# A static instruction plan for a hybrid decoder layer: two more weight slots, later tables, later signals, a split last tile

### Which function is being tuned?

```python
def reference(x, ...):                                   # x: (8, 2048, 1024) float32, one row per core
    h = rmsnorm(x, norm_mix_pre)
    q, k, v, u = split(h @ w_in, 512)                    # 1024 -> 4 x 512
    q, k = rope(q), rope(k)                              # 8 heads x 64
    # MoBA: a query sees its own block of 256 keys (causal inside it) and the 3 fully past
    # blocks with the largest q . mean(k over block); fewer than 3 past blocks: all of them
    y_attn = moba_attention(q, k, v)
    # causal means over 2, 4, 8, 16 tokens minus the token, a 128x128 map per group, bias, scale
    y_pool = pool_mixer(u, w_pool, b_pool, pool_scale)
    x = x + rmsnorm(concat(y_attn, y_pool) @ w_out, norm_mix_post)
    h = rmsnorm(x, norm_ffn_pre)
    a = causal_depthwise_conv3(h @ w_up) + conv_b        # 1024 -> 2 x 2816
    f = (silu(a[..., :2816]) * a[..., 2816:]) @ w_down
    return x + rmsnorm(f, norm_ffn_post)
```

### What was edited?

- Scheduler: signals that come from GpSimd are planned 0.4 us later, signals from other engines to TensorE 0.15 us later by default (transposes of prepared tiles 0.8 us, of `sec1` tiles 1.0 us); a few costs and DMA rates are altered.
- Start: a one-element exponential runs first on ScalarE. The identity and triangle table goes behind the first x tile on the same queue. All four norms of group 0 are recorded before its transposes. Six staging slots instead of four take the weight chunks, the two new ones in the space of x tiles 0 to 3.
- Groups 0 and 1 of attention contract over 64 rows without mask and indicator; all four indicator loads stand behind the q and k of group 1, the mask table and the pool tables behind the second x group, and two memsets are gone.
- `sec1` tiles and up-projection units each wait for the one before; units 4 to 7 and the first four SiLUs also for the last exponential. The squares of `sec1` write their unused result elsewhere.
- The last token tile squares and scales its two 512-column halves apart, and adds and stores them apart.

The diff, cut to its core:

```diff
+    SLACK = {"pool": 0.4}
...
-                return occ + 0.06, occ + 0.14
+                return occ + 0.1, occ + 0.2
...
-    def op(self, eng, fn, rd=(), wr=(), wp=(), deps=(), n=512, kind=None):
+    def op(self, eng, fn, rd=(), wr=(), wp=(), deps=(), n=512, kind=None, slack=None):
         raw = self._collect(eng, rd, wr, wp, deps)
         alts = {eng: (fn,) + self.cost(eng, n, kind)}
-        o = dict(kind="op", sig=False, seq=0, alts=alts)
+        o = dict(kind="op", sig=False, seq=0, alts=alts, slack=0.15 if slack is None else slack)
         return self._add(o, raw, rd, wr, wp)
...
-                rate = self.CAST if o["cast"] else self.RATE
+                rate = self.CAST if o["cast"] else self.RATE * (0.7 if t < 3.0 else 1.0)
...
-                    line[e] = max(line[e], t + 1.2) + o["nbytes"] / (rate * (0.6 if busy else 1.0))
+                    line[e] = max(line[e], t + (1.2 if t > 3.0 else 3.0)) + o["nbytes"] / (rate * (0.6 if busy else 1.0))
...
+                    lat += self.SLACK.get(e, 0.0) + (u["slack"] if ue == "pe" and e != "pe" else 0.0)
...
-        wst = [f32v(a, 2048).rearrange("p (c n) -> p c n", c=8) for a in (aKT + 2048, aKT + 4096, aKT + 6144, aQT + 2048)]
+        wst = [f32v(a, 2048).rearrange("p (c n) -> p c n", c=8) for a in (aKT + 2048, aKT + 4096, aKT + 6144, aQT + 2048, aXS, aXS + 2048)]
...
-        dma("act", "cst", [(cstf, idtri_d.rearrange("p a n -> p (a n)"))], wr=[buf("top8")], nbytes=131072)
-        op("dve", lambda e: e.tensor_copy(out=MEM[:, aCS:aCS + 128].bitcast(BF16), in_=cstf), rd=[buf("top8")], wr=[buf("cst")],
-           n=256)
         op("pool", lambda e: e.memset(mhalf, -0.5), wr=[buf("mhalf")], n=1, kind="set")
-        op("dve", lambda e: e.memset(MEM[64:72, aQT:aQT + 2048], 0.0), wr=[buf("QTm0")], n=1950)
+        op("act", lambda e: e.activation(out=sm[:, 145:146], in_=mhalf, func=AF.Exp), rd=[buf("mhalf")], wr=[buf("tl")], n=1)
...
+        wslot = [0, 1, 2, 3, 4, 5, 0, 1]
+        wst_al = {}
+
         def load_w(n):
             kind, i = WCH[n]
             src = w_qk_d[i] if kind == "qk" else w_vu_d[i]
-            dma("sp", "ws%d" % (n % 4), [(wst[n % 4], src)], wr=[buf("ws%d" % (n % 4))], nbytes=1048576)
+            k = wslot[n]
+            dma("sp", "ws%d" % k, [(wst[k], src)], wr=[buf("ws%d" % k)], deps=wst_al.get(n, ()), nbytes=1048576)
 
         def cast_w(n):
             kind, i = WCH[n]
-            st_, sb = wst[n % 4], buf("ws%d" % (n % 4))
+            st_, sb = wst[wslot[n]], buf("ws%d" % wslot[n])
...
         for tt in range(4):
             first_x(tt)
-            if tt == 1:
-                dma("sp", "c0", [(gcol, gcol_d)], wr=[buf("gcol")], nbytes=4096)
+            if tt == 0:
+                dma("sp", "cst", [(cstf, idtri_d.rearrange("p a n -> p (a n)"))], wr=[buf("top8")], nbytes=131072)
+        op("dve", lambda e: e.tensor_copy(out=MEM[:, aCS:aCS + 128].bitcast(BF16), in_=cstf), rd=[buf("top8")], wr=[buf("cst")],
+           n=256)
+        dma("sp", "c0", [(gcol, gcol_d)], wr=[buf("gcol")], nbytes=4096)
         load_w(0)
+        load_w(1)
         dma("sp", "rp0", [(rpt[0], rope_d[0])], wr=[buf("rp0")])
-        for n in range(1, 4):
+        dma("sp", "c1", [(colp, colp_d), (hm, hm_d)], wr=[buf("c1")], nbytes=8000)
+        for n in range(2, 4):
...
-            transposes(tt, xb, hT_b[tt], xi)
-
-        def transposes(tt, xb, dst_b, xi):
+            return lambda: transposes(tt, xb, hT_b[tt], xi, 0.0 if tt < 4 else 0.8)
+
+        def transposes(tt, xb, dst_b, xi, slack):
             u = Use(rest[0])
             for c in range(8):
-                op("pe", lambda e, c=c: e.transpose(out=bkh[u.ids[0]][:, c * 128:(c + 1) * 128],
+                tr = op("pe", lambda e, c=c: e.transpose(out=bkh[u.ids[0]][:, c * 128:(c + 1) * 128],
                                                     in_=xn[xi][:, c * 128:(c + 1) * 128], identity=ident),
-                   rd=[xb, buf("cst")], n=128, **W(c == 0, u.b[0]))
+                   rd=[xb, buf("cst")], n=128, slack=slack, **W(c == 0, u.b[0]))
+
             def src():
                 return bkh[u.ids[0]].rearrange("p (c n) -> p c n", c=8)
 
             dst = HY[:, :, tt * 128:(tt + 1) * 128]
             sc.either(dict(act=lambda e: e.copy(out=dst, in_=src()), dve=lambda e: e.tensor_copy(out=dst, in_=src())),
                       1024, dict(dve="x2"), rd=u.b, wr=[dst_b])
+            return tr
...
+            nr = 64 if G < 2 else 72
             its = [(h, kt) for h in range(H) for kt in range(nkt)]
             N = len(its)
             qu = [Use(QKB) for _ in its]
@@ -720,10 +731,10 @@
                 nd = kt - 4 * G
                 c0 = max(0, nd) * 128
                 u = qu[n]
-                op("pe", lambda e: e.matmul(bk[u.ids[0]][:, c0:512], lhsT=KT[kt // 4][0:72, h, (kt % 4) * 128:(kt % 4) * 128 + 128],
-                                            rhs=QT[G % 2][0:72, h, c0:512], start=True, stop=(nd < 0)),
-                   rd=[buf("KT%d_%d" % (kt // 4, h // 4)), buf("QT%d_%d" % (G % 2, h // 4)), buf("QTm%d" % (G % 2)),
-                       buf("KTind%d" % (kt // 4))], wr=u.b, n=512 - c0)
+                op("pe", lambda e: e.matmul(bk[u.ids[0]][:, c0:512], lhsT=KT[kt // 4][0:nr, h, (kt % 4) * 128:(kt % 4) * 128 + 128],
+                                            rhs=QT[G % 2][0:nr, h, c0:512], start=True, stop=(nd < 0)),
+                   rd=[buf("KT%d_%d" % (kt // 4, h // 4)), buf("QT%d_%d" % (G % 2, h // 4))] + (
+                       [buf("QTm%d" % (G % 2)), buf("KTind%d" % (kt // 4))] if G > 1 else []), wr=u.b, n=512 - c0)
...
+        last_sec = []
+
         def sec1(tt):
             G, s, u = tt // 4, tt % 4, Use(HIP if tt < 12 else ALLP)
             load_x(tt)
             for dh in range(2):
                 for c in range(8):
-                    op("pe", lambda e, c=c, dh=dh: e.matmul(
+                    mm = op("pe", lambda e, c=c, dh=dh: e.matmul(
                         ps(u)[:, dh * 512:(dh + 1) * 512], lhsT=HY[:, c, tt * 128:(tt + 1) * 128],
                         rhs=w_out_sb[:, c, dh * 512:(dh + 1) * 512], start=(c == 0), stop=(c == 7)),
-                       rd=[yT_b[G], buf("w_out%d" % dh)], **W(c == 0, u.b[dh]))
+                       rd=[yT_b[G], buf("w_out%d" % dh)], deps=last_sec if c == 0 else (), **W(c == 0, u.b[dh]))
+            last_sec[:] = [mm]
...
-            op("act", lambda e: e.activation(out=xn[tt % 2], in_=ps(u)[:, :], func=AF.Square, accum_out=sq[1][:, tt:tt + 1]),
-               rd=u.b, wr=[xb, buf("sq1_%d" % tt)], n=1024, kind="acc")
+            op("act", lambda e: e.activation(out=n1a[tt % 2], in_=ps(u)[:, :], func=AF.Square, accum_out=sq[1][:, tt:tt + 1]),
+               rd=u.b, wr=[nb, buf("sq1_%d" % tt)], n=1024, kind="acc")
...
-            transposes(tt, xb, hT2_b[tt], tt % 2)
+            transposes(tt, xb, hT2_b[tt], tt % 2, 1.0)
...
-            halo_al = union(["c1"])
+            halo_al = union(["mk"])
+            unit = []
...
+                               deps=unit + (last_exp if 4 <= u < 8 else []) if c == tb == 0 else (),
                                **W(c == 0, pr.b[tb]))
                             first = first or mm
+                    unit = [mm]
...
-                       n=1024, kind="sb")
+                       deps=last_exp if n < 4 else (), n=1024, kind="sb")
...
+        def last_tile(p, s):
+            nb = [buf("n1b%d" % (i + 2)) for i in range(2)]
+            for i in range(2):
+                nb[i].r = buf("n1b%d" % i).all()
+            n1, acc = n1b[1], [sq[1][:, 0:1], sq[1][:, 1:2]]
+            part = rv[1][:, 0:1]
+            for hf in range(2):
+                cs = slice(hf * 512, hf * 512 + 512)
+                op("act", lambda e, cs=cs, hf=hf: e.activation(out=n1b[0][:, cs], in_=ps(p)[:, cs], func=AF.Square,
+                                                               accum_out=acc[hf]),
+                   rd=[p.b[hf]], wr=[buf("sqx%d" % hf)], deps=buf("n1b0").all(), n=512, kind="acc")
+                op("dve", lambda e, cs=cs: e.tensor_tensor(out=n1[:, cs], in0=ps(p)[:, cs], in1=g_fpost[:, cs], op=ALU.mult),
+                   rd=[p.b[hf], buf("g3")], wr=[nb[hf]], deps=buf("n1b1").all(), n=512)
+            op("pool", lambda e: e.tensor_scalar(out=part, in0=acc[0], scalar1=1.0 / D, scalar2=EPS, op0=ALU.mult, op1=ALU.add),
+               rd=[buf("sqx0")], wr=[buf("part")], kind="one")
+            op("pool", lambda e: e.tensor_scalar(out=rv[1][:, 1:2], in0=acc[1], scalar1=1.0 / D, scalar2=part, op0=ALU.mult,
+                                                 op1=ALU.add), rd=[buf("sqx1"), buf("part")], wr=[buf("rvx")], kind="one")
+            op("pool", lambda e: e.tensor_tensor(out=rs[1][:, 0:1], in0=rv[1][:, 1:2], in1=mhalf, op=ALU.pow),
+               rd=[buf("rvx"), buf("mhalf")], wr=[buf("rsx")], kind="pow")
+            for hf in range(2):
+                cs = slice(hf * 512, hf * 512 + 512)
```

(52 more changed lines are left out.)

### Where does the old version spend its time?

How to read it: one execution, slowest core, us unless ns; L and a number is a source line. 1 busy time by engine, 2 the same in 40 slices (tenths; PEclk the granted TensorE clock), 3 DMA queues, 4 the chain that set the end, 5 groups by cost and what they waited for, 6 DMA issues and landing times.

```text
span 851.7 us, 13517 instructions; the slowest of 8 cores (846.2 to 851.7 us)
## 1 busy us (share of the span) xinstructions
PE 794.2 (93%) x4148; PEld 377.2 (44%) x4148; DVE 530.1 (62%) x737; ACT 419.0 (49%) x673; POOL 285.2 (33%) x311
## 2 busy tenths in 40 slices
PE   1879899999999999899989999999999999999995
PEld 1465355444444444334434444444444444444442
DVE  4879867856555565747777777305287777772322
ACT  4456377277687778764545444201144444442111
POOL 1452302303215454325556545401134444331000
PEclk9999999999999999989999999999999999999998
DMA  8993203111754443318667666705444444101221
GB/s 259 297 246 100 85 4 112 39 53 39 119 109 118 146 124 125 128 43 163 138 128 151 119 112 111 125 0 198 149 111 79 80 77 75 26 1 50 98 96 53
DMA packets 31429, 91.24 MB, mean 107 GB/s; under 512 B 4480, under 2 KB 10368, under 8 KB 30336
## 3 DMA queue, kind: packets, MB, share of 16 engines
q0 software_dynamic: 13216, 32.77, 22.9%
q1 hardware_dynamic: 18000, 57.49, 20.5%
q10 hardware_dynamic: 144, 0.13, 0.1%
HBM read 100.99 MB, written 16.78 MB: 138 GB/s over the span
## 4 chain that ended last, share of the span: by engine, by line
PE 80%; DVE 7%; issue 4%; DMA 4%; ACT 3%; POOL 2%; SPq 0%; POOLq 0%; DVEq 0%; ACTq 0%
PE ps L822 32%; PE ps L876 18%; PE ps L740 7%; PE ps L723 6%; PE ps L775 6%; PE ps L665 4%; PE ps L574 4%; PE ps L558 2%; DMA MEM<-blkind 2%; DVE MEM L792 1%; DMA MEM<-x 1%; PE ps L728 1%; DMA MEM<-MEM 1%; ACT MEM L830 1%; DVE MEM L580 1%
## 5 line engine op out<-in xcount | busy, mean ns | idle before, releaser
L822 PE MATMUL ps<-MEM 128*128 128x512 bf16 x1408 | 310.5, 380 | 1.3 <-DVE MEM L840 1.3
L822 PEld LDWEIGHTS ps<-MEM 128*128 128x128 bf16 x1408 | 137.6, 98 | 166.5 <-issue 4.2
L737 ACT ACTIVATE MEM<-ps 128x512 bf16<-128x512 f32 (+1 forms) x320 | 159.4, 537 | 71.9 <-PE ps L723 29.6
L830 ACT ACTIVATE MEM<-ps,MEM 128x1024 f32<-128x1024 f32 x88 | 105.9, 1204 | 138.3 <-PE ps L822 130.8
L876 PE MATMUL ps<-MEM 128*128 128x512 bf16 x704 | 152.4, 379 | 0.1
L856 POOL TENSOR_TENSOR MEM<-MEM 128x1024 bf16<-128x1024 f32 x44 | 106.3, 2417 | 122.4 <-DVE MEM L843 81.2
L833 DVE SCALAR_TENSOR_TENSOR MEM<-ps,MEM 128x1023 f32<-128x1023 f32 x88 | 112.8, 1282 | 51.5 <-ACT MEM L830 51.4
L836 DVE SCALAR_TENSOR_TENSOR MEM<-ps,MEM 128x1022 f32<-128x1022 f32 x88 | 112.7, 1281 | 9.2
L740 PE MATMUL ps<-MEM 128*128 128x512 bf16 (+1 forms) x320 | 109.9, 352 | 5.3 <-ACT MEM L737 3.3
L723 PE MATMUL ps<-MEM 72*128 72x512 bf16 (+1 forms) x320 | 110.4, 353 | 3.1 <-DMA MEM<-blkind 1.9
L876 PEld LDWEIGHTS ps<-MEM 128*128 128x128 bf16 x704 | 68.8, 98 | 83.4 <-issue 0.6
(11 more groups left out here) (79 smaller groups left out, 716.1 us busy)
## 6 DMA issues: line engine op xcount, KB each, us to landing
MEM<-w_up_r POOLq DMA_DIRECT2D x44, 512.0 KB, 5.3
MEM<-x SPq DMA_DIRECT2D x32, 512.0 KB, 4.5
x1s<-MEM SPq DMA_DIRECT2D x16, 512.0 KB, 2.9
MEM<-x1s SPq DMA_DIRECT2D x16, 512.0 KB, 3.6
out<-MEM SPq DMA_DIRECT2D x16, 512.0 KB, 2.6
MEM<-w_down POOLq DMA_DIRECT2D x22, 256.0 KB, 6.2
MEM<-w_qk SPq DMA_DIRECT2D x4, 1024.0 KB, 16.6
MEM<-w_vu SPq DMA_DIRECT2D x4, 1024.0 KB, 7.6
```

The lines of the kernel that those rows point to most:

```text
L737: op("act", lambda e, c0=c0, u=u, p=p: e.activation(out=PT[p][:, c0:512], in_=bk[u.ids[0]][:, c0:512], func=AF.Exp, scale=SCALE), rd=u.b, ...
L822: mm = op("pe", lambda e, c=c, half=half, pr=pr, ws=ws, tb=tb: e.matmul(bk[pr.ids[tb]], lhsT=wu[ws][:, c, half * 128:(half + 1) * 128], rh ...
L830: op("act", lambda e, pr=pr, ch=ch, ts=ts: e.activation(out=tA[ts], in_=ps(pr)[:, :], func=AF.Identity, scale=cwb[:, ch, 2:3], bias=cwb[:, ...
```

### What were the times without the change?

| What | Value |
|---|---|
| Median time, 3 runs | 852.98 us |
| Time of the profiled execution, its span on the slowest core | 853.33 us, 851.7 us |
| TensorE busy | 794.2 us (93%) |
| VectorE, ScalarE, GpSimd busy | 530.1, 419.0, 285.2 us |
| Chain that ended last, largest shares | TensorE 80%, VectorE 7%, issue 4%, DMA 4% |
| DMA rate in the second and third of 40 slices (21 to 64 us) | 297 and 246 GB/s |
| Last matmul ends, last VectorE pass begins | 842.43 us, 846.22 us |

### What was expected?

TensorE was taken to set the time, busy 794.2 of 851.7 us, leaving 57 us of idle time to win from. Gains of 4 + 7 + 1.8 = 12.8 us off 852.98 gave 840 us, range 831 to 849.

### Faster or slower?

Run time stayed within half a per cent, up by 0.42%.

The changed kernel takes 856.59 us (855.26 to 857.87) beside 852.98 us for the kernel before: 1.0042 times as long, 95% interval 1.0026 to 1.0059. It is slower by about 3.6 us, where 12.8 us less had been forecast. In some executions (two of seven of the kernel before, run again beside the experiments, and one of four with 64 rows in it) the cores of one die showed a lower clock and the time was 950 to 970 us; every comparison here leaves these out.

The account below looks back on a forecast made before the run.

Parts of the forecast that it names:

- Taking indicator and mask out of the first two groups: Loading phase: heads start some microseconds earlier and the next x tiles land earlier; counted within the 4 us.
- The loading phase: Before and into the first attention group: indicator and mask left out, tables moved behind x; 4 us counted.
- The attention phase: Planning late signals later and SiLU behind the last exponential address 13.5 us of TensorE waits and slow clock; 7 counted.
- The 7.3 us of waits for the second norm: Attention phase: transposes on TensorE wait 7.3 us for the second norm, part of the 13.5 us addressed.
- The rival that was named: End of attention: up-projection waits for the last exponential, TensorE lacks filler, two 6.2 us waits, near 860 us; slower 0.05.
- The tail: Behind the last matmul: halves shorten the square by about 0.5 us and leave one VectorE pass; 1.8 us off the end.

### Why was the prediction wrong?

The main cause: in attention groups 0 and 1 the change contracts the scores over 64 rows instead of 72, and every change between a 64-row and a 128-row matmul costs TensorE 0.10 us. With this alone put into the kernel before, and the order of every engine unchanged, the time rose to 1.018 times (1.0143 to 1.0218), the spans from 847.5 to 862.5 us. With 72 rows put back into the changed kernel, the added rows filled with zeros (which shifts its plan a little), it took 846.27 us, 0.9908 times the kernel before, where the changed kernel takes 1.0042 times. The Trainium skill, TensorEngine Tiling (Array Packing), Key Properties, says that "Changing tiling mode (not just tile) drains the TensorE". The same page of the Trainium skill, Available Configurations, lists 64 by 128 as a configuration apart from 128 by 128. The traces agree in that every change costs time, and put 0.10 us on it, which the page doesn't give; that the 64-row matmuls here run in that other mode is inferred, since no trace names the mode.

Point by point:

- Taking indicator and mask out of the first two groups was counted as a pure gain, a wait less. This step failed. The prediction looked at what the 8 rows cost to load, and put the cost of what the matmul becomes without them at nothing. 72 rows behave like 128 (0.22 us from start to start, mixed or not); 64 rows are another form, and the score matmuls are for the most part interleaved one by one with those of 128 rows. 186 changes of about 0.10 us make 18.5 us on each core. Group 1 gave back nearly all of its part when the 72 rows returned (62.7 us from its first score matmul to its last with 64 rows, 51.4 with 72); group 0 only 3.1 us (39.1 and 36.0), in a stretch where VectorE is busy 28 of the 30 us from 70 to 100.
- The loading phase was to gain 4 us, by heads that start earlier. They did start 4.4 us earlier (51.5 against 55.9 us), but 34 matmuls of the v and u projections, 3.6 us of columns at 2.4 GHz, now stand behind that start and not before it. The start was the wrong thing to count. Even with 72 rows the second attention group started 6.9 us later than before, with the same amount of matmul work behind it, and the third 8.1 us later. VectorE had 13.1 us of work between 50 and 70 us before the change and 7.5 after it (10.2 with 72 rows); between 44 and 72 us it waited 7.9 us for those projections on TensorE, before the change 3.2. What was left undone met a full VectorE behind that (28.1 of 30 us, and 28.2 before the change). TensorE then waited 5.0 us for a rotary product near 99 us, and ran the next 24 matmuls in 8.16 us, 0.34 us each instead of 0.22: the clock had fallen to the lower of its two levels, 1.2 GHz, and rose to 2.4 GHz again at 104.9 us, a mean of 0.69 from 100 to 108 us. Another 2.6 us went into waiting for the pool tables, which the change puts behind the second x group. Which of the reorderings is to blame was not separated.
- The attention phase was to gain 7 us of the 13.5 that were addressed. It gained more. From the start of the third group to the first down-projection it took 346.8 us instead of 361.9, and 349.5 with 72 rows; of this, 1.3 and 0.4 us are matmul work that now comes before that start. The 7.3 us of waits for the second norm are gone, two of the four table loads (1283 ns each) are gone, and behind the end of attention the clock of the profiled core is at its lower level for 3.4 us instead of 6.8. The share of each part of the plan was not separated. The rival that was named, TensorE without filler at the end of attention, two waits of 6.2 us each with nothing won, came about only in small part. In the changed kernel TensorE waits 2.3 us there; with 72 rows it waits 2.9 us for a copy on ScalarE that stands behind SiLU and its table load, and the clock is at its lower level for 3.4 us behind that.
- The tail was to gain 1.8 us. VectorE's end did come 1.5 us earlier, 3.5 instead of 5.0 us behind the last matmul, but the span ended only 0.3 us earlier, as much as GpSimd's last instruction did (2.0 instead of 2.3 us behind the last matmul). The end is set by that instruction, the power for the last norm, and the 6.8 us that its final drain takes from there; the store is through about 3 us before that end (853.0 of 856.3 us). With one tiny GpSimd instruction added behind the last pass the end moved by 1.7 us, and the store did not. The prediction followed the chain of waits, which ends with VectorE's last pass, and never asked what fills the 4 us from there to the end of the span.

Taken together, on the median of the cores and with 72 rows: 8.1 us lost up to the third group, 12.4 won from there to the first down-projection, 0.3 won in the down-projections and 0.3 in the tail, which is the span of 842.5 us instead of 847.5. The time goes by the slowest core and is 0.9908 times that before, about 8 us off against 12.8 forecast. That this lies near the forecast is in part luck: a loss of 8.1 us where 4 us of gain had been counted, and a gain of 12.4 where 7 had been. The row count turned it into a loss.

### What carries over to other kernels?

Before a contraction is made shorter, ask which form the matmul takes: 64 rows mixed one by one with 128 cost 0.10 us at each change, so keep the extra rows as zeros. Grouping the small matmuls should save most changes too, which no run here tried. When an engine is "busy" for longer with the same instructions, compare the distances between their starts; a loss of 15 us stood in no list of waits. An earlier start of one kind of work is no gain by itself: compare how much work lies behind an engine at a later point. Look at what the span's last microseconds contain before work is taken off the chain that leads there: here GpSimd's last instruction sets the end.

### What did the runs show of the hardware?

- Entering a 64-row matmul from a 128-row one costs 96 ns, leaving it 103 ns (medians, same columns); two 64-row matmuls in a row cost about 10 ns between them at three places in the kernel after, and nothing at the one place in the kernel before with 64 rows. The weight load at a change starts 4 ns before its matmul, in both directions; that of a 72-row matmul behind one of 512 columns starts 214 ns ahead (median), when the matmul before it starts.
- GpSimd's drain at the end of the program ends 6.8 us after the end of its last instruction, in all five kernels, one of them with a later last GpSimd instruction; ScalarE's and VectorE's drains took 0.7 to 1.3 us.
